# A decoder layer on eight cores: split buffers in quarters, twenty-four load slots, and the order of work around the last LRU head and the first feed-forward chunks

### What is the reference?

```python
hn = rmsnorm(x, pre_mix_norm)
q, k, v, x_lru, g_lru = split(hn @ w_in)
# attention: A[t,s] = sigmoid(z_ts) * prod_{s<j<t} (1 - sigmoid(z_tj)), z = q.k / sqrt(dh)
# recurrence: xc = causal_conv(x_lru); r, i = sigmoid(block_diag(xc))
#   h_t = a_t h_{t-1} + sqrt(1 - a_t^2) * i_t * xc_t;   y_lru = h * gelu(g_lru)
y = concat(rmsnorm(y_attn), rmsnorm(y_lru))
x = x + rmsnorm(y @ w_out, post_mix_norm)
hn = rmsnorm(x, pre_ffn_norm)
x = x + rmsnorm((silu(hn @ w_gate) * (hn @ w_up)) @ w_down, post_ffn_norm)   # d_ff = 5632
```

### What does the change do?

The high and low buffers of the x weights shrink from two whole chunks to four quarters, split and released by the quarter, and those of the rows of x (xn) for the weighted sums from two times four to four single tiles. The space gives the ring 13 slots in place of 11 and 2 spare ones, and the attention weights' space becomes a 24th slot once they are made. The third quarter of act_hi and act_lo is freed for loads at score step 12, not at weighted sum 12, and the last at 14 and 16. Six of the eight g chunks are used before x tile 7 is done, gates 6 and 7 move, and the last head's recurrence runs on ScalarE and VectorE beneath the first score steps. The first two feed-forward chunks are multiplied twice, once with the residual rows and once with the mixer's output, each turned and scaled by the gains, and VectorE adds the two terms; this TensorE work stands before and around the norm. The loads of x_own and of the gain rows move from after chunk 5 of the output projection to after feed-forward chunk 12. The separate tiles per unit (xs, xc, ...) are the former ones, cut in two. The diff, cut to its core:

```diff
-RING = 11
+RING = 13
...
-    use("g", range(3), 118, 1.8)
-    use("g", range(3, 6), 136, 1.8)
-    use("g", range(6, 8), 145, 1.8)
-    use("k", range(4), 150, 2)
+    use("g", range(4), 118, 1.8)
+    use("g", range(4, 6), 131, 1.8)
+    use("g", range(6, 8), 138, 1.8)
+    use("k", range(2), 141, 2)
+    use("k", range(2, 4), 151, 2)
     Z_START, U_START = 160, 223
-    use("k", range(4, 6), Z_START + 9, 2)
-    use("k", range(6, 8), Z_START + 22, 2)
+    use("k", range(4, 6), Z_START + 5.5, 2)
+    use("k", range(6, 8), Z_START + 19, 2)
     use("out", range(8, 14), Z_START + 45.5, 1.75)
     use("out", range(14, 16), Z_START + 58, 1.75)
-    use("xn", [0], U_START, 1)
-    use("xn", [1], U_START + 3, 1)
+    use("xn", [0], U_START + 2, 1)
+    use("xn", [1], U_START + 12, 1)
     for n in range(8):
-        use("v", [n], U_START + 5 + 6.3 * n, 6.3)
+        use("v", [n], U_START + 1 + 6.35 * n, 6.3)
         if n in (1, 3):
-            use("xn", [2 + n // 2], U_START + 12 + 6.3 * n, 1)
-    use("out", range(8), U_START + 55, 1.75)
+            use("xn", [2 + n // 2], U_START + 17.5 + 6.4 * n, 1)
+    use("out", range(8), U_START + 52, 1.75)
     FFN_START = U_START + 79
...
+        own_flat = own[:, :, :].rearrange("p k n -> p (k n)")
+        uT = [own_flat[:, 0:NC], own_flat[:, NC:2 * NC], q_sb[:, :]]
 
 
         ring = sb("ring", [P, RING, CHUNK])
         with ExitStack() as mix:
             act_hi = sb("act_hi", [P, KT, SEQ], F32R, mix)
...
+            wx_hi = sb("wx_hi", [P, 4, CHUNK // 4], F32R, mix)
+            wx_lo = sb("wx_lo", [P, 4, CHUNK // 4], F32R, mix)
...
 
-        xn_hi, xn_lo = (t[:, 8:16, :].rearrange("p (u b) n -> p u b n", u=2) for t in (act_hi, act_lo))
+        xn_buffers = [t[:, 12:16, :].rearrange("p (u h) (b n) -> p u h b n", h=2, b=TB)[:, u, :, :, :]
+                      for t in (act_hi, act_lo) for u in range(2)]
+        xn_hi, xn_lo = ([t[:, part, :, :] for t in xn_buffers] for part in range(2))
 
...
         for n in range(8):
             u = n % 4
-            first_free[RING + n] = (z_step if u < 2 else u_made, 4 * (u + 1))
-            free_at.append(Z_START + 14 + 13 * u if u < 2 else U_START + 42 + 12 * (u - 2))
+            first_free[RING + n] = (z_step, 4 * (u + 1)) if u < 3 else (u_made, 14 if n == 3 else 16)
+            free_at.append(Z_START + (12.5, 26, 35)[u] if u < 3 else U_START + (43 if n == 3 else 49.5))
         for n in range(2):
-            first_free[RING + 8 + n] = (x_done, HEADS)
-            free_at.append(132)
-        for n in range(2):
-            first_free[RING + 10 + n] = (wide_turned, 4 * (n + 3))
-            free_at.append(Z_START + 32 + 11 * n)
+            first_free[RING + 8 + n] = (wide_turned, 4 * (n + 3))
+            free_at.append(Z_START + 31 + 9.5 * n)
+        first_free[len(slots) - 1] = (weight_split, TB)
+        free_at.append(U_START)
...
+        wx_place = {h: m for m, h in enumerate(SPLIT_ORDER[:4])}
+        for m, h in enumerate(SPLIT_ORDER[4:]):
+            wx_place[h] = wx_place[USE_ORDER[m]]
         def unit_bank(unit):
-            return bank[(0, 1, 2, 7, 4, 5, 3, 6)[unit] if unit < 8 else 4 + unit % 2]
...
-                if key == ("out", 5):
-                    sp.wait_ge(weight_split, TB)
+                if key == ("gu", 12):
+                    sp.wait_ge(u_made, KT)
                     sp.dma_start(resid[:, :], x_own).then_inc(tail_loaded, 16)
-                    sp.wait_ge(pairs_ready, 1)
+                    sp.wait_ge(lru_done, HEADS)
...
+                    h, cols = 4 * n + kt // 4, slice(kt % 4 * P, (kt % 4 + 1) * P)
+                    if kt % 4 == 0:
+                        pe.wait_ge(wx_split, SPLIT_ORDER.index(h) + 1)
+                    mm = products(bank[n % 4], (wx_hi[:, wx_place[h], cols], wx_lo[:, wx_place[h], cols]),
                                   (act_hi[:, kt, :], act_lo[:, kt, :]), kt == 0, kt == KT - 1)
-                if kts[-1] == KT - 1:
-                    mm.then_inc(x_done, 1)
+                    if kt % 4 == 3:
+                        mm.then_inc(x_quarter, 1)
 
             def later_tile(n, halfway=None):
...
-            own_rows("g", bank[6], range(3))
-            later_tile(7)
-            gates(6)
-            own_rows("g", bank[6], range(3, 6))
-            gates(7)
+            own_rows("g", bank[6], range(4))
+            def between_halves():
+                gates(6)
+                own_rows("g", bank[6], range(4, 6))
+            later_tile(7, between_halves)
             own_rows("g", bank[6], range(6, 8))
 
             pe.wait_ge(x_out, HEADS - 1)
             pe.wait_ge(qT_ready, 1)
             queries_wide(0)
-            pe.wait_ge(x_out, HEADS)
+            gates(7)
             pe.wait_ge(g_scaled, 1)
-            queries_wide(1)
-            pe.wait_ge(gelu_ready, 1)
-            pe.wait_ge(wide_out_d, 2)
-            turn(bank[7], g_sb, HH, g_turned)
             turn_wide(0)
             for kt in range(KT):
...
                     turn_wide(kt + 1)
                 scores(kt)
+                if kt == 0:
+                    queries_wide(1)
+                if kt == 5:
...
                     for k in range(2):
                         kt = 2 * n + k
                         for hp in range(2):
                             at = (2 * k + hp) * NC
...
+            turn_raw(bank[1], resid)
+            for b in range(2):
+                gain_across(0, b, bank[7 * b])
+            for n in range(4, HEADS):
+                rows_out("out", yT[:, n, :], n, bank[3:5], False, n == HEADS - 1)
+            pe.wait_ge(raw_out, 1)
+            into_ffn(0, [0], bank[2], x_turned, True, False, used=False)
+            pe.wait_ge(mix_ready, 1)
+            turn_raw(bank[1], mixed)
+            into_ffn(0, [1], bank[2], x_turned, False, False, used=False)
+            pair_sum(3, 2)
+            pe.wait_ge(raw_out, 2)
+            into_ffn(0, [0], bank[3], mixed_turned, True, False)
+            for b in range(2):
+                pe.wait_ge(resid_ready, b + 1)
+                turn(bank[7 * b], resid[:, b * NC:(b + 1) * NC], 4, normed_turned)
+            into_ffn(0, [1], bank[3], mixed_turned, False, True)
+            pe.wait_ge(mean_ready, 3)
+            pair_sum(4, 3)
 
             def turn_gu(i):
                 pe.wait_ge(gu_out, i + 1)
...
+            act.wait_ge(lru_done, HEADS - 1)
+            wq_part(0)
+            wq_part(1)
+            gate_values(HEADS - 1)
+            wide_part(1)
+            wq_part(2)
+            for which in range(3):
+                decay(HEADS - 1, which)
+            wq_part(3)
+            wide_part(2)
+            wq_part(4)
+            mult_root(HEADS - 1)
+            wq_part(5)
+            act.wait_ge(g_scaled, 1)
+            nc.scalar.activation(g_sb[:, :], g_sb[:, :], ACT.Gelu_apprx_tanh).then_inc(gelu_ready, 1)
+            for kt in range(6, KT):
+                wq_part(kt)
+                if kt == 7:
+                    wide_part(3)
 
...
+                copy_high(xn_hi[kt % 4], xn_chunk(kt), xn_high)
 
             for n, cols in enumerate(halves):
                 act.wait_ge(soft_ready, n + 1)
                 copy_high(soft_hi[:, cols], soft[:, cols], soft_high)
-            xn_part(0, 0)
+            xn_part(0)
...
+                rest(by_head(wq_lo[:, kt % 2, :]), by_row(bank[3 + kt % 2 * 3]), by_head(wq_hi[:, kt % 2, :]),
+                     wq_split)
+            wq_rest(0)
+            wq_rest(1)
             wide_rest(1)
+            wq_rest(2)
+            wq_rest(3)
+            recur_in(HEADS - 1)
+            wide_rest(2)
+            wq_rest(4)
+            wq_rest(5)
+            recur_on(HEADS - 1)
+            wq_rest(6)
             dve.wait_ge(g_turned, 1)
-            nc.vector.tensor_tensor(pairs[:, :].rearrange("p (a n) -> p a n", a=2),
-                                    ident[:, 0:OWN].unsqueeze(1).broadcast_to([P, 2, OWN]),
-                                    ident[:, OWN:P].unsqueeze(1).broadcast_to([P, 2, OWN]), ALU.add)\
-                .then_inc(pairs_ready, 1)
+            dve.wait_ge(lru_done, HEADS)
             yl = yT[:, HEADS:2 * HEADS, :]
             step(nc.vector.tensor_tensor(y_raw.rearrange("p (h c) n -> p h c n", h=2),
                                          h_own[:, :, :].rearrange("p (h c) n -> p h c n", h=2),
                                          bank[7].rearrange("p (c h n) -> p h c n", c=HH, h=2), ALU.mult))
+            wq_rest(7)
+            wide_rest(3)
...
```

More of the change, by code:

```diff
@@ L184, in decoder_layer @@
                 soft_lo = sb("soft_lo", [P, SC], F32R, weights)
-            with ExitStack() as queries:
-                wq_hi = sb("wq_hi", [P, 2, SEQ], F32R, queries)
-                wq_lo = sb("wq_lo", [P, 2, SEQ], F32R, queries)
+        with ExitStack() as queries:
+            wq_hi = sb("wq_hi", [P, 2, SEQ], F32R, queries)
+            wq_lo = sb("wq_lo", [P, 2, SEQ], F32R, queries)
         with ExitStack() as tail:
```

(175 more changed lines are left out.)

201 lines of the change are left out of this document (104 added, 97 removed).

### Where does the old version spend its time?

The page is one execution under the profiler, slowest core; times in us unless marked ns, Lnnn a source line. Parts: engine busy times, 40 slices in busy tenths (PEclk is TensorE's granted clock), DMA queues, the critical chain, the costliest instruction groups (busy, mean ns, idle before and its releaser), DMA issues.

```text
span 661.1 us, 6164 instructions; the slowest of 8 cores (656.6 to 661.1 us)
## 1 busy us (share of the span) xinstructions
PE 537.7 (81%) x2636; PEld 265.9 (40%) x2636; DVE 165.7 (25%) x250; ACT 164.8 (25%) x214; POOL 2.6 (0%) x13
## 2 busy tenths in 40 slices
PE   1999999998999999998999976666666666666664
PEld 1786666654776688733333321111111111111111
DVE  3775898536233821002000000000000000000002
ACT  3761889547225733402000000000000000000001
POOL 1000000000000000000000000000000000000000
PEclk9999999999999999997999999999999999899999
DMA  8999855469998999999999999999999999999994
GB/s 250 331 335 344 291 193 187 157 248 318 346 343 283 316 344 343 344 347 315 345 345 345 339 340 334 334 339 348 340 336 341 333 346 346 336 347 328 346 339 156
DMA packets 30331, 208.10 MB, mean 315 GB/s; under 512 B 4560, under 2 KB 4576, under 8 KB 5216
## 3 DMA queue, kind: packets, MB, share of 16 engines
q1 hardware_dynamic: 28976, 207.65, 92.4%
q10 hardware_dynamic: 1328, 0.06, 0.1%
HBM read 207.17 MB, written 0.52 MB: 314 GB/s over the span
## 4 chain that ended last, share of the span: by engine, by line
PE 48%; DMA 43%; ACT 4%; DVE 3%; issue 1%; SPq 0%; DVEq 0%
DMA ring<-w_in_ffn 11%; DMA ring<-w_down 10%; DMA spare<-w_in_ffn 10%; PE z_ps L669 9%; DMA late<-w_down 6%; PE bank L558 5%; PE z_ps L392 5%; PE z_ps L394 5%; PE z_ps L393 5%; DMA late<-w_in_ffn 4%; PE bank L392 3%; PE bank L453 3%; PE bank L394 3%; PE bank L393 3%; PE bank L547 2%; DMA ring<-w_x 2%
## 5 line engine op out<-in xcount | busy, mean ns | idle before, releaser
L669 PE MATMUL z_ps<-ring,own 128*64 128x512 f32 x288 | 69.3, 611 | 26.7 <-DMA ring<-w_in_ffn 26.3
L669 PE MATMUL z_ps<-late,own 128*64 128x512 f32 x264 | 62.4, 601 | 19.6 <-DMA late<-w_in_ffn 19.6
L558 PE MATMUL bank<-ring,h_sb 128*64 128x512 f32 x184 | 43.1, 599 | 15.0 <-DMA ring<-w_down 15.0
L392 PE MATMUL z_ps<-act_hi,wx_hi 128*128 128x512 f32 x96 | 39.9, 416 | 15.1 <-DVE act_lo L953 13.7
L669 PEld LDWEIGHTS z_ps<-ring,own 128*64 128x64 f32 x288 | 18.9, 138 | 72.2 <-DMA ring<-w_in_ffn 39.1
L921 ACT ACTIVATE silu_sb<-z_ps 128x256 f32<-128x256 f32 x6 | 2.3, 383 | 178.6 <-PE z_ps L460 178.6
L669 PEld LDWEIGHTS z_ps<-late,own 128*64 128x64 f32 x264 | 16.9, 136 | 61.2 <-DMA late<-w_in_ffn 35.0
L921 ACT ACTIVATE silu_sb<-bank 128x256 f32<-128x256 f32 x5 | 1.9, 383 | 155.5 <-PE bank L460 155.5
L558 PE MATMUL bank<-late,h_sb 128*64 128x512 f32 x120 | 28.6, 601 | 14.7 <-DMA late<-w_down 13.8
L394 PE MATMUL z_ps<-act_hi,wx_lo 128*128 128x512 f32 x96 | 38.4, 400 | 0.0
L393 PE MATMUL z_ps<-act_lo,wx_hi 128*128 128x512 f32 x96 | 38.3, 399 | 0.0
(11 more groups left out here) (206 smaller groups left out, 750.6 us busy)
## 6 DMA issues: line engine op xcount, KB each, us to landing
ring<-w_in_ffn SPq DMA_DIRECT2D x36, 1024.0 KB, 33.2
late<-w_in_ffn SPq DMA_DIRECT2D x33, 1024.0 KB, 32.7
ring<-w_down SPq DMA_DIRECT2D x23, 1024.0 KB, 33.5
ring<-w_out_rows SPq DMA_DIRECT2D x16, 1024.0 KB, 13.6
late<-w_down SPq DMA_DIRECT2D x15, 1024.0 KB, 33.5
spare<-w_in_ffn SPq DMA_DIRECT2D x12, 1024.0 KB, 32.3
ring<-w_x SPq DMA_DIRECT2D x8, 1024.0 KB, 16.1
ring<-w_q SPq DMA_DIRECT2D x8, 1024.0 KB, 17.1
```

The lines of the kernel that those rows point to most:

```text
L392: pe.matmul(ps, lh, rh, start=start, stop=False, skip_group_check=shared)
L558: mm = pe.matmul(banks[c // 2][hp * OWN:(hp + 1) * OWN, :], lhs, chunk(kind, n)[:, c * NC:(c + 1) * NC], start=first, stop=last)
L669: mm = pe.matmul(ps[hp * OWN:(hp + 1) * OWN, :], own[:, kt, :], chunk("gu", 8 * i + n)[:, at:at + NC], start=kt == 0, stop=kt == KT - 1)
```

### How fast was the old version?

| | before |
|---|---|
| time, median of 3 (lowest to highest) | 663.57 us (663.11 to 664.03) |
| the profiled execution, its own time | 662.78 us |
| span of its slowest core (all: 656.6 to 661.1) | 661.1 us |
| TensorE busy | 537.7 us (81%) |
| VectorE, ScalarE busy | 165.7, 164.8 us (25% each) |
| moved by DMA | 208.10 MB, mean 315 GB/s |
| chain that ended last | TensorE 48%, DMA 43%, ScalarE 4%, VectorE 3% |
| moved from 0 to 140 us (windows of 20 us added) | 35.8 MB |
| moved from 0 to 215 us (windows added) | 59.6 MB |

### Faster or slower?

Faster: a run takes 1.1% less time than it did.

The change made the kernel faster: the ratio to the kernel before is 0.9887 (95% interval 0.9863 to 0.9911), 7.5 us of 663.8, so about 656.3 us; two executions gave 655.75 and 656.71 us. In the profiled execution two cores of one die ran some 20 us longer at a lower clock, so it is read here on core 3 of the other die, and profiles of the experiments on such a core too.

A forecast was written before the change was run, and what follows sets the result against it. The prediction took landed loads to bound the kernel: 8.6 us ahead by score step 4 plus 3.0 us from the later pause made 11.6, less 3 us taken back, 8.6 us gained: 655 us, 80% between 650.5 and 660.5.

The forecast's parts named there:

- the end is set by the loads: Kernel's end: DMA never pauses from 215 us, so only chunks landed by the last pause move it, 3.08 us each.
- up to five chunks more: Loads at 139 us: two more slots and three more g chunks used early let up to five more chunks in.
- a limit of 46 chunks: Before score step 4: 33 used chunks plus 13 slots; kernel before reaches about 44.5 at 172 us, new one 46 at 168.
- 4 us of earlier release: Score step 4 frees slots at 168 us, not 172; with 1.5 chunks this makes 8.6 us ahead.
- the pause at 205 to 215 us: Load pause of 3.0 us in all, said to fall as two slots come at score step 12.
- 3 us go back: Taken back for xn slots held longer and loads held until the last weighted sum, before feed-forward chunk 13.
- The other side of the forecast: Last weighted sum, about 271 us: DMA dries up some 10 us, x tiles delayed, end 665 us; slower by over 0.2%: 0.08.
- TensorE's own savings: The 1.3 us idle at 155 to 160 us and the gap at the norm: removing them doesn't count directly.

### Why was the prediction right, and where it wasn't?

Main cause: the kernel ends with its loads, and some two more chunks of 1.05 MB have landed when the last pause of the loads is over (2.5 on core 3, 2.0 by the medians over cores); at 3.08 us each that is 6 to 8 us, and the measured gain is 7.5 us (ratio 0.9887). Two slots that come free at score step 12 are what it hangs on. With these two alone held back to weighted sum 12 the ratio was 0.9989, on a second chip, and with the 24th slot and the last quarter (together with them the late slots) held back too it was 1.0026, on the first chip. The score steps come 2 to 3 us earlier as well, but that gained nothing without the slots: with the late slots held back the last turn of the wide queries still ended at 201.4 us, 2.8 us ahead of the kernel before. And the slots can't make up for late steps: with the last head's recurrence put ahead of the scores these steps were 6.9 us later than in the kernel before, and the ratio was 1.0076, 5.0 us slower, on the second chip. What exactly the 2 to 3 us are worth with the slots in place was not isolated.

- That the end is set by the loads, and only the number of chunks landed after the last pause counts: right. When the first two feed-forward chunks were multiplied only once, as in the kernel before, TensorE idled 4.2 us more and ran at a clock of 0.81 for 140 us, and the ratio stayed at 0.9900.
- That up to five chunks more can be in at 139 us, from two ring slots and three g chunks: wrong, 2.2 were (2.4 by the medians). The step put what the smaller split buffers cost at nothing. Loaded x weights stay in their slots longer (the sync engine waited 42.2 us for their splits between 80 and 140 us, 11.2 before), and with the two added ring slots held back until x tile 7 was done the new kernel was 2.0 chunks behind the old at 105 us. Up to there these slots only make good that loss; that the buffers caused it is argued from the waits, as no run had the larger buffers back. The gain at 140 us appears after 120 us, and the trace shows the g chunks being used in that stretch; putting three of them behind x tile 7 gave 0.9918, which the interval doesn't separate from 0.9887.
- That both kernels come to a limit of 46 chunks ahead of score step 4, so that the lead there is 1.5 chunks plus 4 us of earlier release, 8.6 us in all: right in size by luck. It measured 2.8 chunks at 165 us, which is 8.6 us, but most of it was there at 140 us (2.2 chunks on this core, 2.4 by the medians) and no limit cut it: the loads paused in neither kernel between 160 and 180 us (320 to 354 GB/s), and the steps came 2 to 3 us earlier, not 4. Nor is it a term that adds to the next. With the late slots held back the same 2.7 chunks were there at 165 us and none at 290 us. A lead was carried through the next pause only with the slots that came free ahead of it.
- That the pause at 205 to 215 us falls, for 3.0 us: the mechanism was right and its worth mis-sized. From 205 to 225 us the lead grows by 1.3 chunks, 4.0 us, but what the two slots do is keep the lead that was there as well: with them alone held back the ratio was 0.0102 higher, or 6.8 us.
- Not foreseen: the lead shrinks by 0.9 chunk (2.8 us) between 165 and 205 us. The small pause at 180 to 185 us (272 GB/s against 324) is 0.25 chunk of it; the rest is spread over windows without a pause, and its cause is open.
- That 3 us go back for slots of xn held longer and for loads held until the last weighted sum: right in kind and nearly in size. From 260 to 290 us the lead loses 1.2 chunks, 3.7 us, around a pause at 270 to 275 us at 240 GB/s. The sync engine stands 6.0 us there until the last weighted sum lets it load x_own, and the wait for the xn splits was 7.5 us from 240 to 275 us. The other side of the forecast, that loads dry up there for some 10 us and the lead is lost, came true in this small measure only.
- That TensorE's own savings don't count directly: right for the norm's gap, and misleading for the 1.3 us idle before the scores. The forecast counted steps 4 us earlier as a release of slots, and that was 3.0 us on core 3 and 1.8 us by the medians; but the run with the recurrence ahead showed how hard the score steps bind: TensorE 9.9 us later made the kernel 12.5 us slower than the changed one (9 to 16, by ratios from two chips).

The sum came out at 655 us against about 656.3 measured, partly because errors of opposite sign cancelled. Forecast were 8.6 + 3.0 - 3 = 8.6 us. On core 3 the same terms measured 8.6, 4.0 and -3.7 us; the loss between 165 and 205 us took another 2.8 us, and 1.5 us came back between 290 and 320 us, 7.6 us in all. The share of the g order, that of the two early slots with the late ones in place, and the split between the 24th slot and the last quarter (0.9989 and 1.0026 differ by about 0.004 with both held) stay open.

### What carries over to other kernels?

Where a fixed stream of loads sets the end, count what has landed at the last pause, not the pauses removed ahead of it: find the last windows in which the loads pause, ask which slot they wait for there, and free that one. A smaller buffer between a load and its use gives space and may take some back, as loaded data waits in its slot longer; the waits of the issuing engine show it. An engine's time counts in full while its steps free slots that the loads need, and not at all once its steps no longer hold the loads up: here the same engine was worth about a microsecond per microsecond at 155 us and nothing at 300 us.

### What did the runs show of the hardware?

TensorE's granted clock fell to 0.50 after it had idled from about 153 us. That cost little beside the idle time: TensorE idled 8.8 us more than in the changed kernel (on the other chip), and its steps came 9.9 us later, which leaves about 1 us. In another execution it stood at 0.81 from 310 to 450 us with TensorE busy for nearly all of it. The Trainium skill advises to keep the matmul engine as highly utilized as possible ("Perfetto Trace Analysis", section Optimization Strategies); these traces agree at 155 us and show no such gain at 300 us, where DMA ran at 336 to 356 GB/s whatever TensorE did. In windows of 50 us from 300 to 600 us the load rate of a core stayed at 332 to 347 GB/s where the kernel before took 664.1 us, and at 333 to 341 GB/s on the second chip, where it took 670.7 us.
